# Token positions broadcast as bytes and gates fetched by element gathers in a mixture-of-experts kernel

## The edit

The broadcast rows of B and C hold only the positions, as unsigned bytes (256 B per partition; before, 2 KB with gates). They come from a new table of bytes in DRAM. The gates are no longer picked from broadcast rows: VectorE works out an index for each partition, and GpSimd fetches the gates with two more indirect DMAs per pass, one element of 4 bytes for each of 128 partitions. An empty slot points at a row of zeros. The first pass of a layer waits ahead of these fetches until the table of gates is stored.

The down product of B, which overwrites the PSUM bank that holds A's up part, waited for a_ready (A's product, split into high and low). Now it waits for silu_a_done and for up_read, signalled by VectorE's multiplication that reads the up part; the wait for a_ready stands ahead of A's own down product. On ScalarE the cast of the second piece of B for the next pass moves behind the two copies of C's output and the casts of the gathered rows of B; on VectorE the matching low part moves behind the low part of those rows.

```diff
@@ sync engine
                 def load_rows_bc(it):
-                    sp.dma_start(row_b[:], ranked_dram[it * 4 + 1].partition_broadcast(P)).then_inc(row_b_loaded, 16)
-                    sp.dma_start(row_c[0:HALF], ranked_dram[it * 4 + 2].partition_broadcast(HALF)).then_inc(row_c_loaded, 16)
-                    sp.dma_start(row_c[HALF:P], ranked_dram[it * 4 + 3].partition_broadcast(HALF)).then_inc(row_c_loaded, 16)
+                    sp.dma_start(row_b[:], place_dram[it * 4 + 1].partition_broadcast(P)).then_inc(row_b_loaded, 16)
+                    sp.dma_start(row_c[0:HALF], place_dram[it * 4 + 2].partition_broadcast(HALF)).then_inc(row_c_loaded, 16)
+                    sp.dma_start(row_c[HALF:P], place_dram[it * 4 + 3].partition_broadcast(HALF)).then_inc(row_c_loaded, 16)
...
                         if j == C11 and more:
-                            sp.wait_ge(place_c_ready, done(layer, place_c_ready, it + 1))
+                            sp.wait_ge(token_ready, done(layer, token_ready, it + 1))
@@ gpsimd
-                def gather(it):
+                def gather(it, first=False):
...
+                    if first:
+                        pool.wait_ge(ranked_stored, done(layer, ranked_stored, 32))
+                        pool.sem_inc(pool_turn, 1)
+                    for col, index in enumerate((gate_at_b, gate_at_c)):
+                        pool.indirect_dma_start(gate_in[:, col:col + 1], None, ranked_dram, bass.IndirectOffsetOnAxis(ap=index[:, 0:1], axis=0))\
+                            .then_inc(gate_loaded, 16)
+
+                gather(0, True)
@@ tensor engine
                     pair_piece(1, (C11, C21))
-                    pe.wait_ge(a_ready, done(layer, a_ready, it + 2))
+                    pe.wait_ge(silu_a_done, done(layer, silu_a_done, it + 2))
+                    pe.wait_ge(up_read, done(layer, up_read, it + 1))
                     pe.wait_ge(b_t_sb, done(layer, b_t_sb, it + 1))
                     pe.wait_ge(split_done, cast(layer, split_done, it, BD))
...
                     pe.wait_ge(split_done, cast(layer, split_done, it, AD))
+                    pe.wait_ge(a_ready, done(layer, a_ready, it + 2))
@@ scalar engine
                 act.wait_ge(ranked_ps, done(layer, ranked_ps, 1))
-                nc.scalar.copy(ranked[:].rearrange("p a t -> p (a t)"), ps[0:NE, 2, :]).then_inc(ranked_sb, 1)
+                nc.scalar.copy(ranked[:], ps[0:NE, 2, 0:SEQ])
+                nc.scalar.copy(ranked_place[:], ps[0:NE, 2, SEQ:2 * SEQ]).then_inc(ranked_sb, 1)
                 act.wait_ge(ranked_sb, done(layer, ranked_sb, 1))
-                act.dma_start(ranked_dram, ranked[:]).then_inc(ranked_stored, 16)
+                act.dma_start(ranked_dram[0:NE * SEQ].rearrange("(r t) a -> r (t a)", t=SEQ), ranked[:]).then_inc(ranked_stored, 16)
+                act.dma_start(place_dram, ranked_place[:]).then_inc(ranked_stored, 16)
...
                     if not final:
                         high(it + 1, B0)
-                        high(it + 1, B1)
                     act.wait_ge(c_half_ps, done(layer, c_half_ps, it + 1))
...
                         gathered_b(it + 1, 0)
+                        high(it + 1, B1)
                         act.wait_ge(unit_used, used(layer, it, AD))
                         high(it + 1, A0)
@@ vector engine, tokens()
-                        nc.vector.scalar_tensor_tensor(found[:, i, :], row[:, 1, :], slot_col[:, i:i + 1], token_row[:],
+                        nc.vector.scalar_tensor_tensor(found[:, i, :], row[:], slot_col[:, i:i + 1], token_row[:],
...
+                    nc.vector.tensor_tensor(gate_at_b[:], token[:, 0:1], gate_base[:, 0:1], ALU.add)
+                    nc.vector.tensor_tensor(gate_at_c[:], token[:, 1:2], gate_base[:, 1:2], ALU.add).then_inc(token_ready, 1)
@@ vector engine, step()
-                    places(place_b, row_b, gate_b, 0, final).then_inc(place_b_ready, 1)
-                    if not final:
+                    if final:
+                        nc.vector.tensor_scalar(place_b[:], row_b[:], slot_col[:, 0:1], None, ALU.is_equal).then_inc(place_b_ready, 1)
+                        nc.vector.tensor_scalar(place_c[:], row_c[:], slot_col[:, 1:2], None, ALU.is_equal).then_inc(place_c_ready, 1)
+                    else:
                         dve.wait_ge(o_b_free, done(layer, o_b_free, it))
                         out_row(token_out, 0, float(SEQ))
-                    dve.wait_ge(xc_ps, done(layer, xc_ps, it + 1))
-                    places(place_c, row_c, gate_c, 1, final).then_inc(place_c_ready, 1)
+                        nc.vector.tensor_scalar(gate_base[:], gate_base[:], float(4 * SEQ), None, ALU.add)
+                    dve.wait_ge(gate_loaded, done(layer, gate_loaded, it * 32 + 32))
+                    nc.vector.tensor_copy(gate[:], gate_in[:])
                     dve.drain()
...
-                    nc.vector.tensor_tensor(gated[:], up, row_a[:].unsqueeze(1).to_broadcast([P, FC, SEQ]), ALU.mult)
+                    nc.vector.tensor_tensor(gated[:], up, row_a[:].unsqueeze(1).to_broadcast([P, FC, SEQ]), ALU.mult)\
+                        .then_inc(up_read, 1)
...
                     else:
                         low(it + 1, B0)
+                        gathered_lo(it + 1, 0)
                         low(it + 1, B1)
-                        gathered_lo(it + 1, 0)
                         low(it + 1, A0)
```

More of the change, by code:

```diff
@@ L23 @@
 U32 = mybir.dt.uint32
+U8 = mybir.dt.uint8
 ALU = mybir.AluOpType
@@ L144, in build @@
         table_col = sb("table_col", [P, 1])
+        first_gate = sb("first_gate", [P, 2])
         tie_row = sb("tie_row", [NE, NE])
@@ L200, in build @@
         row_a = sb("row_a", [P, SEQ], where=mo)
[L201 to L205, removed]
+        row_b = sb("row_b", [P, SEQ], U8, where=mo)
+        row_c = sb("row_c", [P, SEQ], U8, where=mo)
+        gate_in = sb("gate_in", [P, 2], where=mo)
+        gate = sb("gate", [P, 2], where=mo)
+        gate_at_b = sb("gate_at_b", [P, 1], U32, where=mo)
+        gate_at_c = sb("gate_at_c", [P, 1], U32, where=mo)
+        gate_base = sb("gate_base", [P, 2], where=mo)
         found = sb("found", [P, 2, SEQ], where=mo)
@@ L212, in build @@
         spare = sb("spare", [P, 2], where=mo)
-        ranked = sb("ranked", [NE, 2, SEQ], where=mo)
+        ranked = sb("ranked", [NE, SEQ], where=mo)
+        ranked_place = sb("ranked_place", [NE, SEQ], U8, where=mo)
         by_expert = sb("by_expert", [NE, 2, SEQ], where=mo)
@@ L293, in build @@
         t5_dram = nc.dram_tensor("t5_by_distance", (NH, HANKEL), F32, kind="Internal").ap()
-        ranked_dram = nc.dram_tensor("gates_by_rank", (NE, 2, SEQ), F32, kind="Internal").ap()
+        ranked_dram = nc.dram_tensor("gates_by_rank", ((NE + 1) * SEQ, 1), F32, kind="Internal").ap()
+        place_dram = nc.dram_tensor("places_by_rank", (NE, SEQ), U8, kind="Internal").ap()
         x_loaded = sem("x_loaded")
@@ L395, in build @@
         ranked_sb = layer_sem("ranked_sb", 1)
-        ranked_stored = layer_sem("ranked_stored", 16)
+        ranked_stored = layer_sem("ranked_stored", 32)
         row_a_loaded = layer_sem("row_a_loaded", 16 * NIT)
@@ L400, in build @@
         token_ready = layer_sem("token_ready", NIT)
+        gate_loaded = layer_sem("gate_loaded", 32 * NIT)
+        up_read = layer_sem("up_read", NIT)
         xg_b_loaded = layer_sem("xg_b_loaded", 16 * NIT)
@@ L409, in build @@
         a_ready = layer_sem("a_ready", 1 + NIT, 1)
-        place_b_ready = layer_sem("place_b_ready", NIT)
-        place_c_ready = layer_sem("place_c_ready", NIT)
+        place_b_ready = layer_sem("place_b_ready", 1)
+        place_c_ready = layer_sem("place_c_ready", 1)
         silu_b_done = layer_sem("silu_b_done", NIT)
@@ L571, in load_piece @@
                         .then_inc(raw_loaded[j % RING], 16)
+                gate_rows = ranked_dram.rearrange("(r t) a -> r (t a)", t=SEQ)
                 def load_row_a(it):
-                    sp.dma_start(row_a[:], ranked_dram[it * 4, 0].partition_broadcast(P)).then_inc(row_a_loaded, 16)
+                    sp.dma_start(row_a[:], gate_rows[it * 4].partition_broadcast(P)).then_inc(row_a_loaded, 16)
                 def load_rows_bc(it):
-                    sp.dma_start(row_b[:], ranked_dram[it * 4 + 1].partition_broadcast(P)).then_inc(row_b_loaded, 16)
-                    sp.dma_start(row_c[0:HALF], ranked_dram[it * 4 + 2].partition_broadcast(HALF)).then_inc(row_c_loaded, 16)
-                    sp.dma_start(row_c[HALF:P], ranked_dram[it * 4 + 3].partition_broadcast(HALF)).then_inc(row_c_loaded, 16)
+                    sp.dma_start(row_b[:], place_dram[it * 4 + 1].partition_broadcast(P)).then_inc(row_b_loaded, 16)
+                    sp.dma_start(row_c[0:HALF], place_dram[it * 4 + 2].partition_broadcast(HALF)).then_inc(row_c_loaded, 16)
+                    sp.dma_start(row_c[HALF:P], place_dram[it * 4 + 3].partition_broadcast(HALF)).then_inc(row_c_loaded, 16)
```

(42 more changed lines are left out.)

## The program it belongs to

```python
def _moe(x, w_router, router_bias, w_gu, w_down, w_sh_gu, w_sh_down):
    xt = x.reshape(b * s, d)                       # 256 tokens x 1024
    scores = jax.nn.sigmoid((xt @ w_router).astype(jnp.float32))
    _, sel = lax.top_k(scores + router_bias.astype(jnp.float32), TOP_K)   # 8 of 64 experts
    s_sel = jnp.take_along_axis(scores, sel, axis=-1)
    g = s_sel / jnp.sum(s_sel, axis=-1, keepdims=True) * ROUTED_SCALE
    gates_t = jnp.zeros_like(scores).at[jnp.arange(n)[:, None], sel].set(g).T.astype(x.dtype)

    def add_expert(e, acc):
        h = xt @ w_gu[e]                           # 1024 x 512
        a = jax.nn.silu(h[:, :D_EXPERT]) * h[:, D_EXPERT:]
        return acc + (a * gates_t[e][:, None]) @ w_down[e]   # 256 x 1024

    routed = lax.fori_loop(0, N_EXPERTS, add_expert, jnp.zeros_like(xt))
    hs = xt @ w_sh_gu
    shared = (jax.nn.silu(hs[:, :D_SHARED]) * hs[:, D_SHARED:]) @ w_sh_down
    return (routed + shared).reshape(b, s, d)
```

## Where the time went without the edit

| | |
|---|---|
| median of 3 runs | 1718.08 us (1715.15 to 1721.16) |
| the profiled execution's own time | 1716.77 us |
| its span | 1714.7 us |
| granted TensorE clock, mean | 0.982 |
| TensorE busy | 1593.8 us, 93% |
| TensorE weight loads | 1200.7 us, 70% |
| VectorE busy | 908.7 us, 53% |
| ScalarE busy | 753.2 us, 44% |
| GpSimd busy | 354.7 us, 21% |
| DMA | 550.07 MB in 147347 packets, mean 321 GB/s |
| chain that ended last | TensorE 61%, DMA 17%, VectorE 8%, ScalarE 5% |

### Profiler output for the unedited kernel

The page is one execution under the profiler, slowest core; times in us unless marked ns, Lnnn a source line. Parts: engine busy times, 40 slices in busy tenths (PEclk is TensorE's granted clock), DMA queues, the critical chain, the costliest instruction groups (busy, mean ns, idle before and its releaser), DMA issues.

```text
span 1714.7 us, 28077 instructions
## 1 busy us (share of the span) xinstructions
PE 1593.8 (93%) x9734; PEld 1200.7 (70%) x9734; DVE 908.7 (53%) x1395; ACT 753.2 (44%) x1019; POOL 354.7 (21%) x243
## 2 busy tenths in 40 slices
PE   6989999999999999999889999999999999999995
PEld 5878766666666676676688886666666666776663
DVE  0766545555544555555448655455555544555545
ACT  3664344444444444444246644444444444444442
POOL 6672011111111111111255710111111111111110
PEclk8999999999999999999989999999999999999998
DMA  9434799999999999999873429999999999999993
GB/s 317 147 100 123 280 366 373 372 373 378 378 374 379 379 371 374 375 357 380 306 242 123 124 92 371 377 375 374 372 378 377 374 365 366 373 377 376 377 386 130
DMA packets 147347, 550.07 MB, mean 321 GB/s; under 512 B 12860, under 2 KB 52200, under 8 KB 114024
## 3 DMA queue, kind: packets, MB, share of 16 engines
q1 hardware_dynamic: 122288, 467.77, 70.8%
q0 software_dynamic: 21056, 76.56, 16.4%
q10 hardware_dynamic: 3960, 5.17, 0.9%
HBM read 509.33 MB, written 40.12 MB: 320 GB/s over the span
## 4 chain that ended last, share of the span: by engine, by line
PE 61%; DMA 17%; DVE 8%; ACT 5%; issue 4%; DVEq 3%; SPq 1%; POOL 0%; ACTq 0%; POOLq 0%; PEldq 0%
DMA raw<-in_w_exp_gu_dram 11%; PE ps L1131 10%; PE ps L1157 8%; PE ps L1011 6%; PE ps L1013 6%; PE ps L1012 6%; DMA raw<-in_w_exp_down_dram 6%; PE ps L770 5%; PE ps L1033 4%; ACT w_hi L1484 4%; PE ps L1040 3%; PE ps L1191 3%; PE ps L927 2%; DVEq L1912 2%; PE ps L1172 2%
## 5 line engine op out<-in xcount | busy, mean ns | idle before, releaser
L1846 DVE TENSOR_TENSOR raw_r<-raw,w_hi 128x2048 fp32r<-128x2048 f32 x192 | 439.6, 2291 | 459.6 <-ACT w_hi L1484 459.5
L1484 ACT CAST w_hi<-raw 128x2048 fp32r<-128x2048 f32 x192 | 364.9, 1901 | 358.6 <-DMA raw<-in_w_exp_down_dram 238.1
L1011 PE MATMUL ps<-x_hi,w_hi 128*128 128x256 f32 x1072 | 305.9, 285 | 0.0
L1013 PE MATMUL ps<-x_hi,raw_r 128*128 128x256 f32 x1072 | 301.9, 282 | 0.0
L1012 PE MATMUL ps<-x_lo,w_hi 128*128 128x256 f32 x1072 | 300.8, 281 | 0.0
L1157 PE MATMUL ps<-raw,xc 128*64 128x512 f32 x1024 | 233.9, 598 | 0.0
L1011 PEld LDWEIGHTS ps<-x_hi,w_hi 128*128 128x128 f32 x1072 | 202.3, 189 | 28.8 <-issue 27.6
L1012 PEld LDWEIGHTS ps<-x_lo,w_hi 128*128 128x128 f32 x1072 | 201.9, 188 | 1.5
L1013 PEld LDWEIGHTS ps<-x_hi,raw_r 128*128 128x128 f32 x1072 | 201.7, 188 | 0.0
L1157 PEld LDWEIGHTS ps<-raw,xc 128*64 128x64 f32 x1024 | 67.8, 136 | 119.4 <-issue 115.0
L708 POOL DMA_INDIRECT xg_b<-x_by_token,token_b x32 | 32.1, 1005 | 500.0 <-DVE token_c L1824 500.0
(11 more groups left out here) (352 smaller groups left out, 2793.2 us busy)
## 6 DMA issues: line engine op xcount, KB each, us to landing
raw<-in_w_exp_gu_dram SPq DMA_DIRECT2D x256, 1024.0 KB, 8.8
raw<-in_w_exp_down_dram SPq DMA_DIRECT2D x128, 1024.0 KB, 8.0
raw<-in_w_in_dram SPq DMA_DIRECT2D x22, 1024.0 KB, 8.0
raw<-in_w_out_dram SPq DMA_DIRECT2D x8, 1024.0 KB, 5.0
row_b<-gates_by_rank SPq DMA_DIRECT2D x30, 256.0 KB, 8.6
row_c<-gates_by_rank SPq DMA_DIRECT2D x60, 128.0 KB, 7.7
sums_by_token<-zeros POOLq DMA_DIRECT2D x10, 512.0 KB, 6.0
raw<-in_w_sh_gu_dram SPq DMA_DIRECT2D x4, 1024.0 KB, 5.1
```

What stands on the lines that cost most here:

```text
L1011: nc.tensor.matmul(o, h, x_hi[:, c, :], start=(first and i == 0), stop=False, skip_group_check=True)
L1013: last = nc.tensor.matmul(o, l, x_hi[:, c, :], start=False, stop=(final and i == 3), skip_group_check=True)
L1484: nc.scalar.copy(w_hi[CAST[j] % 3][:], raw[:, j % RING, 0:UNIT_F]).then_inc(hi_done, 1)
L1846: nc.vector.tensor_tensor(raw_r[:, s, 0:UNIT_F], raw[:, s, 0:UNIT_F], w_hi[CAST[j] % 3][:], ALU.subtract)\
```

## Timing with the edit

Faster: a run takes 1.3% less time than it did.

The change takes the kernel from 1719.62 us (median of 4 runs, 1715.15 to 1721.49) to 1696.07 us (4 runs, 1688.99 to 1699.24): a ratio of 0.9867 with a 95% interval of 0.9836 to 0.9897. The profiled execution of the changed kernel took 1697.4 us, with a span of 1695.6 us.

The account below looks back on a forecast made before the run. It took DMA engines and TensorE as both close to full in the expert loops. 30 x (0.3 + 0.25) = 16 us off, about 2 us back: 1718 - 14 = 1704 us, range 1684 to 1730.

Parts of the forecast that it names:

- The second cast: Cast of B's second piece moved behind the gathered rows: shortens no transfer, counted as nothing.
- the transfers: Position rows and gate gathers per pass: 1.2 us gained in bytes, 0.6 us lost in packets; net gain taken 0.3 us.
- the losses ahead of the loops: Start of each layer, where the first gates wait for a stored table: about 2 us back in all.
- Only if the transfers shrink too: Expert loops: TensorE's idle 1.46 us per pass, some 44 us over about 30 passes, winnable only with smaller transfers.
- The way to the slower side that was named: 4-byte packets hold the saturated DMA engines 62 ns or more; pass grows some 0.6 us or more, about 1736 us; slower 0.25.
- two reductions of VectorE: VectorE's removed gate reductions lie ahead of a wait for TensorE, so their removal is worth nothing.
- the bound: B's down product: work behind it needs a_c, so at most 0.56 us moves forward, not 2.37 us; 0.25 us taken.

## Afterwards

### Why the prediction had the direction and the range, and where its steps missed

The kernel went from 1719.62 to 1696.07 us; forecast were 1704 us and a range of 1684 to 1730 us. The time lies in the range and the direction is right, but that the sum of 14 us came near the 23.6 us measured is in part luck. The second cast was counted at nothing and decides the sign; the transfers were sized at 0.3 us per pass, and their packets took 1.3 us less; the losses ahead of the loops were 2 us for a measured 8.7 us; and what the half clock costs was no term at all.

**The main cause of the measured outcome.** The gain is made by moving ScalarE's cast of B's second piece behind the gathered rows, together with one or both of the two other parts (the byte rows with the gates' gathers, and the earlier release of B's down product), and by none of them alone. With that cast left where it was, bytes, gathers and release made the kernel 2.9% slower (1767.87 us); with it moved as well, 1.3% faster. The move by itself changed nothing that can be told (ratio 0.9983, interval 0.9958 to 1.0007); with the byte rows and gathers it gave 0.9896, with the release 0.9912, with both 0.9867. In the old order ScalarE waited for the second piece to land before it copied C's outputs and cast B's gathered rows, and TensorE, which needs the bank that these are read from, waited behind that for xb_lo, the low part of these rows that VectorE makes from the bank. This cost 15.4 us before. Whatever brought TensorE to this place sooner made it wait longer there: 57.3 us with the lighter rows alone, 37.9 us with the release alone, 66.2 us with both. With the cast moved the wait is 1.5 us or less in each kernel, and time gained elsewhere in a pass stays gained. In the two stretches of 14 passes TensorE's idle time fell from 52.5 to 25.8 us: the wait for xb_lo from 14.3 to 1.5 us, and the wait at B's down product and the transposes behind it from 38.0 to 23.0 us. The move has two halves, ScalarE's cast and the matching low part on VectorE, and they were not tried apart.

In the changed kernel ScalarE's and VectorE's work stands like this in one pass (timeline view):

```profile
712.48 1.90 ACT L1514 CAST w_hi<-raw 128x2048 fp32r<-128x2048 f32 x1 [3.56 <-DMA raw<-in_w_exp_gu_dram]
714.28 0.58 ACT L1571 COPY o_c<-ps 128x512 f32<-128x512 f32 x1
...
716.04 1.08 ACT L1520 CAST xb_hi<-ps 128x512 fp32r<-128x512 f32 x2 [0.47 <-PE ps L1065]
717.00 1.92 ACT L1514 CAST w_hi<-raw 128x2048 fp32r<-128x2048 f32 x1
...
716.66 1.29 DVE L1887 TENSOR_TENSOR xb_lo<-ps,xb_hi 128x512 fp32r<-128x512 f32 x2
...
718.66 1.06 PE L1065 MATMUL ps<-ident,xg_c 128*128 128x128 f32 x8
```

The gathered rows now wait for TensorE's transposes only (0.47 us), the second cast runs beside the low part, and TensorE's row has no wait.

**"The second cast shortens no transfer; I count nothing for it": wrong.** It shortens none, but it decides what waits while one lands. The wait for xb_lo was in the waits of the kernel before, 15.4 us in 18 waits, 14.2 us of them in the first layer, and the prediction left it out. Counting nothing was right for the move alone; it was wrong because the parts were costed one by one on the old order, where each of the others runs into this wait.

**"Only if the transfers shrink too": wrong.** The prediction said that TensorE's idle time could be won only with smaller transfers, since the DMA share was 1.02. With the moved cast and the release on the old rows, 550.07 MB as before, the kernel took 1703.07 us, a ratio of 0.9912.

**The clock.** A wait of TensorE costs more than its length where the clock falls behind it. With the lighter rows alone, multiplications of 0.40 us took 0.63 us right after a wait of 3.95 us, the granted clock of that pass was 0.96, and the loops had 30.7 us at 1.2 GHz in place of 2.4 GHz; before it was 6.8 us, in the changed kernel none. One of the falls in the kernel before came behind a wait of 1.88 us for xb_lo, and eight transposes took 1.62 us there in place of 1.16. If half of the time at half clock is lost, an estimate, that is 12 us of the 35 us by which the lighter rows alone were slower; TensorE's busy time in the two stretches of 14 passes was 14.4 us longer there. In the changed kernel it is 1.6 us longer than before, so no part of the gain is seen to come from the clock. The clock did not fall behind every wait: one of 2.37 us in the kernel before and one of 2.77 us with the lighter rows alone left it where it was. The Trainium skill's page "TensorE: Matmul & The Clock Gate", section "HAM oscillation — how this bites in real kernels", tells of a kernel in which a wait for data throttles the engine, and the next piece of work starts cold. The traces agree for the wait of 3.95 us and show the same behind shorter ones, such as the 1.88 us. The three kernels that have the moved cast with one or both of the other parts, and nothing added, have no half clock in their loops.

**The transfers: a gain, but sized from the wrong row.** The prediction priced 512 small packets per pass at 62 ns each, from a queue whose packets held 1.3 KB on average, 2.0 us per pass, and was left with 0.3 us of gain. In the trace after, the 7680 packets of 256 B of the position rows took 18 ns each, where the 2048 B ones before took 102 ns. That is 40 us less time of each of the 16 engines over the kernel, 1.3 us per pass. The gates' 8192 elements appear as 1024 packets of 32 B of 15 ns, 1 us of each engine in all: 32 packets per pass, where the prediction counted 256. The Trainium skill's page "DMA: Bandwidth & Descriptors", section "Specifications", says that transfers under 512 B fall below line rate. The trace agrees: 256 B in 18 ns are 14 GB/s for an engine, 2048 B in 102 ns are 20 GB/s; but a rate is not yet a price: the small packet moved its bytes more slowly and still took only about a sixth of the large one's time. The way to the slower side that was named, 4-byte packets holding the engines, did not come.

How much of the 1.3 us per pass reached the time depends on the rest. With the cast moved, the lighter rows took the ratio from 0.9983 to 0.9896, about 15 us or 0.5 us per pass, the losses at the layers' starts included. With the release there as well it went from 0.9912 to 0.9867, about 8 us, with intervals that overlap. These differences are those of the whole part, not of the volume alone: it also removes two reductions of VectorE, which the prediction held to be worth nothing, and lets the sync engine go on earlier, and no run takes these apart. That the engines' freed time is worth less than its length fits TensorE's own work being near, 39.46 us of a pass of 39.68 us, but was not tried.

**The release: the bound held, the size depends on the order.** The prediction said that the wait of B's down product for a_lo, the low part of A's product (46.5 us in all), would not go but turn into one for a_c, C's product, which the transposes behind it need, and took 0.25 us of at most 0.56 us per pass. The wait for a_lo is gone, and there are 34.0 us for a_c. With the cast moved and the old rows, the release gave a ratio of 0.9912 for 0.9983, 12 us or 0.4 us per pass. On top of the lighter rows and the moved cast it gave 0.9867 for 0.9896, which the intervals don't tell apart. Alone it made the kernel 1.1% slower. Its span was 18.7 us longer: 9.5 us in the two stretches of 14 passes, where TensorE waited 1.4 us less and was busy for 10.9 us more, with 20.5 us at half clock in the loops in place of 6.8 us; the rest lies between and around the loops. The half clock can account for some 7 us, an estimate; what made the remainder is open.

**The layers' starts: 2 us counted, 4.5 us found.** From a layer's first gather to its second one takes 27.87 and 26.98 us in place of 25.59 and 24.73. There GpSimd waits 12.0 us in both layers together until the tables are stored, and VectorE then waits 1.8 us for the first gates; the rest of the 4.5 us was not followed. A further loss was not foreseen: the stretch up to the first gather is 4.2 us longer. In all five kernels with the byte table it was 188.8 to 191.7 us, in the four without 184.8 to 187.0. The memsets and the store that GpSimd does ahead of its first split of weights have grown, and TensorE waited 11.3 to 15.1 us for those splits, against 9.3 to 9.8 us. That this store is the reason was not tried by itself.

### What to carry to other kernels

Where an engine that evacuates PSUM also prepares the next weights, look at what stands behind each wait for a transfer in its order: work that frees a bank belongs ahead of work that can wait. Parts of a change that act on one loop can't be priced one by one: here two of three were losses alone (1.0205 and 1.0111) and gains once the third was there, so cost each against the waits that are left when the others are made, and look at small waits too, since they are where the next gain runs into. Price small packets from packets of their own size, not from a queue's mean.

### What the runs showed of the hardware

- A packet of 256 B took 18 ns on its DMA engine and one of 2048 B 102 ns; 4-byte elements gathered by GpSimd's indirect DMA went into SBUF as packets of 32 B, 15 ns each.
- Moving 13.8 MB less did not raise the DMA rate: the loops moved 373 and 374 GB/s before and 372 and 369 GB/s after. With the lighter rows alone, where TensorE waited 57.3 us for xb_lo, a pass of 44.89 us had a DMA share of 0.92 at 332 GB/s. This fits transfers that wait for slots freed late by TensorE: the queue that loads the weights waited 150.9 us for B's gate and up products there, 94.6 us before.
- The clock fell to 1.2 GHz behind single waits of TensorE of 1.88 and 3.95 us. In the kernel before this happened twice in the loops (6.8 us), with the lighter rows alone eight times (30.7 us), and in the changed kernel not at all. Waits of 2.37 and 2.77 us passed without it.
